# Layer 1's modulation: from the convolved projection to the first feed-forward layer

## The chip, the cores and the metric

The kernel runs on one core of a Trainium2 chip, as one program. The metric is the device time of one execution in microseconds. TensorE (PE in the profile) does the matmuls, VectorE (DVE), ScalarE (ACT) and GpSimd (POOL) work on tiles, SyncE (SP) issues most of the transfers; each runs its own list of instructions in order, and they meet at semaphores. Three runs of the kernel before took 3071.58, 3074.90 and 3075.23 us.

## The reference, cut to what matters

Two layers on x of 1024 tokens by 1024 features. Each layer makes six vectors of 1024 numbers from c, the modulation, and uses them for scales, shifts and gates:

```python
cs = jax.nn.silu(c)
for l in range(DEPTH):
    mod = cs @ ada_w[l] + ada_b[l]              # 1024 x 6144 matrix, one row
    sh1, sc1, gt1, sh2, sc2, gt2 = ...split(mod, 6)
    h = rmsnorm(x, norm_g[l, 0]) * (1.0 + sc1) + sh1
    y = parallel_mixer(h, ...) if l % 2 == 0 else fourier_mixer(h, ...)
    x = x + gt1 * rmsnorm(y, norm_g[l, 1])
    h = rmsnorm(x, norm_g[l, 2]) * (1.0 + sc2) + sh2
    y = conv_glu(h, ffn_up[l], ffn_conv[l], ffn_down[l])
    x = x + gt2 * rmsnorm(y, norm_g[l, 3])
```

`conv_glu` multiplies h by an up matrix (1024 by 5632), convolves each feature over three neighbouring tokens, takes gelu of one half times the other, and multiplies by a down matrix. Layer 0's mixer begins with a projection, part of which is convolved in the same way. The modulation of layer 1 depends on c alone; its first use is at the end of layer 0's feed-forward layer, where h of layer 1 is made.

## The kernel before, in words

The stages run one behind the other, with a barrier between them: the head of layer 0's modulation, the first norm, the projection to q, k and v (`project_qkv`, tiles `qkv_...`), the convolved projection (`project_convolved`, tiles `za_...`), attention, the recurrence, the mixer's output, the feed-forward layer 0 (`conv_glu`, tiles `cg_...`), the Fourier mixer, and the feed-forward layer 1. All matmuls of the large products take operands that are split in a high and a low part; a product is three matmuls (L304 to L306).

**A chunk of modulation.** `ModulationStream` makes 512 of the 6144 numbers at a time. SP loads 2 MB of the matrix (L171) and 2 KB of the bias (L172). VectorE adds eight rows into an accumulator of 128 by 512, one instruction per row, each behind the one before (L181). TensorE sums the 128 partitions by a matmul with a column of ones (L189; the trace shows it as two). ScalarE copies the resulting row out of PSUM (L192) and issues its store (L195). Layer 1 has twelve chunks; before the change they run in the convolved projection, three to each four tiles, with three slots for matrix, accumulator and row.

**The convolved projection.** Sixteen tiles of 128 columns. A tile's weights come in by SP, are split by ScalarE (L615) and GpSimd (L657), TensorE makes 48 matmuls, ScalarE scales the result (L620) and VectorE adds the two neighbours (L666, L669). Behind three of four tiles TensorE makes the sum of a chunk.

**The first phase of the feed-forward layer.** The up product runs over 22 pairs of a gate tile and a value tile. Pairs 0 and 1 are done plainly; each pair from 2 on is done by a scheme of seven products (items 0 to 6) of 12 matmuls each, with sums of weights made by GpSimd and sums of products made by VectorE. Per item ScalarE splits a high part (L2287) and GpSimd a low part (L2401); three buffers take turns, so a split for an item can be made once the item three before it is done. GpSimd also makes four sums of weights per pair (L2412, L2414, L2418, L2423). ScalarE copies the first product out of PSUM (L2350); VectorE adds the parts (L2494, L2497, L2503, L2506, L2508, L2511, L2513). For each of the two tiles ScalarE scales (L2311) and VectorE convolves (L2451, L2454); then ScalarE takes gelu (L2315) and VectorE multiplies (L2460), both in the pair behind. SP stores the product (L2221) and loads the weights of the pair after next (L2217), 1 MB a pair.

The order on each engine is written out by hand, pair by pair. On ScalarE of a pair it is: copy of item 0's product, two splits, gelu, three splits, L2311 of the value tile, two splits, L2311 of the gate tile; the splits are always those of three items ahead. The second phase of the layer, the down product, uses memory that the split features of the first have left.

Of the kernel before, what the change touches and what calls it, by code (L numbers as in the profile page):

```python
# [14 lines left out]
P = 128  # L15
D = 1024
# [138 lines left out]
class ModulationStream:  # L155
# [3 lines left out]
    def __init__(self, nc, s, slots, consts):  # L159
        self.nc, self.slots = nc, slots  # L160
        self.silu, self.ones = consts["silu"], consts["ones"]
        self.w, self.bpad, self.acc = s.sb("mw", [P, slots, KT, CHUNK]), s.sb("mb", [P, slots, CHUNK]), s.sb("macc", [P, slots, CHUNK])
        self.row = s.sb("mrow", [1, slots, CHUNK])
        self.ps = s.ps("mps", [P, 2, CHUNK])
# [31 lines left out]


# [112 lines left out]
def project_qkv(nc, mix_in, h_hi, h_lo, consts, rope_cos, rope_sin, qk_d, v_d, ada_w, ada_b, mod_d):  # L310
# [6 lines left out]
    with ExitStack() as ctx:  # L317
# [18 lines left out]
        ms = ModulationStream(nc, s, 2, consts)  # L336
# [219 lines left out]
def project_convolved(nc, mix_in, conv_cols, h_hi, h_lo, z_d, ada_w, ada_b, mod_d, consts):  # L556


    M = 4 * WA // P
    B = 4  # L560
    w_v = mix_in[0].rearrange("(t p) (m c) -> m p t c", p=P, c=P)
    with ExitStack() as ctx:
# [10 lines left out]
        CI = 6 * D // CHUNK * B // M  # L573
        ms = ModulationStream(nc, s, CI, consts)
# [3 lines left out]
        def _(sp):  # L578
            def load_chunk(e, r):
                ms.load(sp, ada_w[1].rearrange("(t p) (e n) -> e p t n", p=P, n=CHUNK)[bass.ds(e, 1)].rearrange("o p t n -> p (o t) n"),  # L580
                        ada_b[1].rearrange("(e n) -> e n", n=CHUNK)[bass.ds(e, 1)], r)

# [11 lines left out]
            sp.wait_ge(ms.pad_clear, 1)  # L594
            for r in range(CI):
                load_chunk(r, r)
# [14 lines left out]
        def _(act):  # L611
# [11 lines left out]
            def chunk_out(i, r):  # L623
                act.wait_ge(ms.sum_done, i * CI + (r + 1 + CI))
                act.wait_ge(ms.stored[r], i * 16 + 16)
                ms.copy_row(r % 2, r)
                act.wait_ge(ms.row_done, i * CI + (r + 2))
                ms.store(act, mod_d[1].rearrange("(e n) -> e n", n=CHUNK)[bass.ds(i * CI + r, 1)], r)

            def turn(i, last):  # L630

                for j in range(B):
# [9 lines left out]
            for r in range(CI):  # L642
                act.sem_inc(ms.stored[r], 16)
            act.sem_inc(ms.row_done, 1)
# [4 lines left out]
            for r in range(CI):  # L649
                act.wait_ge(ms.stored[r], 16 + 16 * M // B)  # L650
# [9 lines left out]
        def _(dve):  # L660
            ms.clear()
            dve.sem_inc(conv_done, 2)
            with dve.Fori(0, M // B) as i:
                for j in range(B):
# [6 lines left out]
                    if j < CI:  # L671
                        dve.wait_ge(ms.loaded[j], i * 32 + 32)
                        dve.wait_ge(ms.sum_done, i * CI + (j + 1))
                        for k in range(KT):
                            ms.add_row(dve, i * CI + j, j, k)

        @block.tensor
        def _(pe):
            def add_up(i, r):
                pe.wait_ge(ms.acc_done, i * CI + (r + 1))  # L680
                pe.wait_ge(ms.row_done, i * CI + (1, 1, 2)[r])
                ms.add_up(r % 2, r)

            pe.sem_inc(ms.sum_done, CI)
            pe.sem_inc(mm_done, 2)
            with pe.Fori(0, M // B) as i:
                for j in range(B):
# [8 lines left out]
                    if j >= 1:  # L696
                        add_up(i, j - 1)
# [1389 lines left out]
def conv_glu(nc, name, up_w, down_w, conv_cols, h, consts, x_src, x_dst, gate_row, norm_row, columns, act_d):  # L2087
# [26 lines left out]
    with ExitStack() as ctx:  # L2114
# [25 lines left out]
        block = s.block()  # L2140

# [70 lines left out]
        def _(sp):  # L2212
# [25 lines left out]
            load_up(1)  # L2238
            for g in range(NG - 1):
# [725 lines left out]
```

## Time and profile before

| what | us |
|---|---|
| median of three runs | 3074.9 |
| the profiled execution, its own time | 3071.72 |
| its span, first to last instruction | 3069.9 |
| TensorE busy | 2658.7 (87%) |
| VectorE busy | 1577.3 (51%) |
| ScalarE busy | 1129.5 (37%) |
| GpSimd busy | 979.2 (32%) |

The mean granted TensorE clock is 0.931 of full speed. The page gives busy shares for the whole span; the share within one stage is read from the view of stretches, and an engine's busy time says nothing by itself on who waits for whom. Matmuls overlap in the records (one is shown as 0.39 us and the next starts 0.23 us after it), so for TensorE the distance between starts is what counts.

### The profile page before, as it was taken

How to read it: one execution, taken by the hardware profiler on the slowest of the kernel's cores; microseconds unless marked ns; L12 is line 12 of the kernel's file. 1: busy time of each engine (PE TensorE's matmuls, PEld its weight loads, DVE VectorE, ACT ScalarE, POOL GpSimd, SP SyncE). 2: the span in 40 equal slices, each digit the busy share in tenths (PEclk: the TensorE clock that was granted, in tenths of full speed). 3: DMA queues.
4: the chain of work that ended last, by engine and by line, in shares of the span. 5: the costliest groups of instructions: out<-in, count | busy, mean ns of one | idle time of the engine just before them, and what ended most of it. 6: DMA issues, size and time to landing. Idle time of an engine off the chain costs nothing. (4 is left out here: it accounts for less than half of the span.)

```text
span 3069.9 us, 55055 instructions
## 1 busy us (share of the span) xinstructions
PE 2658.7 (87%) x23104; PEld 2154.1 (70%) x23104; DVE 1577.3 (51%) x2253; ACT 1129.5 (37%) x1774; POOL 979.2 (32%) x660
## 2 busy tenths in 40 slices
PE   2698997965789989558899999999778899999998
PEld 1576775731789889347688888877556688888887
DVE  4463664503555454416555556445626555556445
ACT  2211224523434333224344444445324344444434
POOL 0411111003212111142577775000131577775000
PEclk9799998987899999769899999999879899999999
DMA  4555745046311310332222223754032222223654
GB/s 167 161 179 175 240 171 149 16 148 245 93 44 47 83 44 4 117 118 83 70 84 85 85 83 131 245 170 148 30 96 83 75 88 85 83 83 135 236 187 143
DMA packets 301852, 361.14 MB, mean 118 GB/s; under 512 B 31652, under 2 KB 227585, under 8 KB 301613
## 3 DMA queue, kind: packets, MB, share of 16 engines
q1 hardware_dynamic: 291966, 351.38, 35.1%
q10 hardware_dynamic: 9648, 6.34, 0.6%
q8 instruction: 179, 2.93, 0.4%
q14 instruction: 59, 0.48, 0.1%
HBM read 282.12 MB, written 75.55 MB: 117 GB/s over the span
## 5 line engine op out<-in xcount | busy, mean ns | idle before, releaser
L2401 POOL TENSOR_TENSOR cg_u_lo<-cg_u_raw,cg_u_hi 128x512 fp32r<-128x512 f32 x216 | 329.3, 1533 | 136.4 <-ACT cg_u_hi L2287 136.4
L304 PE MATMUL cg_ps<-m_hi,cg_u_hi 128*128 128x512 f32 x844 | 331.3, 393 | 33.0 <-POOL cg_u_lo L2401 28.7
L306 PE MATMUL cg_ps<-m_hi,cg_u_lo 128*128 128x512 f32 x844 | 330.8, 392 | 0.0
L305 PE MATMUL cg_ps<-m_lo,cg_u_hi 128*128 128x512 f32 x808 | 316.0, 391 | 0.0
L2287 ACT ACTIVATE cg_u_hi<-cg_u_raw 128x512 fp32r<-128x512 f32 x216 | 132.1, 629 | 386.5 <-PE cg_ps L306 234.1
L304 PEld LDWEIGHTS cg_ps<-m_hi,cg_u_hi 128*128 128x128 f32 x844 | 159.9, 189 | 68.2 <-POOL cg_u_lo L2401 29.5
L304 PE MATMUL cg_ps<-over_y_tx,cg_u_hi 128*128 128x512 f32 x480 | 186.7, 389 | 0.0
L305 PE MATMUL cg_ps<-over_y_tx,cg_u_hi 128*128 128x512 f32 x480 | 186.7, 389 | 0.0
L306 PE MATMUL cg_ps<-over_y_tx,cg_u_lo 128*128 128x512 f32 x480 | 186.7, 389 | 0.0
L306 PEld LDWEIGHTS cg_ps<-m_hi,cg_u_lo 128*128 128x128 f32 x844 | 159.7, 189 | 33.6
L2451 DVE SCALAR_TENSOR_TENSOR cg_z<-cg_ps,top_conv_f,cg_z 128x1023 f32<-128x1023 f32 x88 | 112.9, 1283 | 133.8 <-ACT cg_z L2311 133.8
L305 PEld LDWEIGHTS cg_ps<-m_lo,cg_u_hi 128*128 128x128 f32 x808 | 152.9, 189 | 31.8
L2702 POOL TENSOR_TENSOR m_lo<-fft_over_f_f,m_hi 128x1024 fp32r<-128x1024 f32 x8 | 18.8, 2352 | 332.8 <-ACT m_hi L2695 332.8
L2401 POOL TENSOR_TENSOR cg_u_lo<-cg_u_s,cg_u_hi 128x512 fp32r<-128x512 f32 x80 | 103.8, 1298 | 63.0 <-ACT cg_u_hi L2287 63.0
L1517 POOL TENSOR_TENSOR rw_kd<-rw_kd,rw_kx 128x512 f32<-128x512 f32 x16 | 23.6, 1475 | 304.7 <-ACT rw_kd L1465 304.7
L2454 DVE SCALAR_TENSOR_TENSOR cg_z<-cg_ps,top_conv_f,cg_z 128x1023 f32<-128x1023 f32 x88 | 112.9, 1283 | 3.1
L304 PE MATMUL za_ps<-h_hi,za_w_hi 128*128 128x512 f32 x256 | 101.7, 397 | 11.3 <-POOL za_w_lo L657 11.3
L657 POOL TENSOR_TENSOR za_w_lo<-za_w_raw,za_w_hi 128x1024 fp32r<-128x1024 f32 x16 | 38.3, 2394 | 227.7 <-ACT za_w_hi L615 227.7
L2311 ACT ACTIVATE cg_z<-cg_ps,top_conv_f 128x1024 f32<-128x1024 f32 x88 | 98.2, 1116 | 20.9 <-DVE cg_ps L2508 11.6
L306 PEld LDWEIGHTS cg_ps<-over_y_tx,cg_u_lo 128*128 128x128 f32 x480 | 90.1, 188 | 18.8
L305 PEld LDWEIGHTS cg_ps<-over_y_tx,cg_u_hi 128*128 128x128 f32 x480 | 90.1, 188 | 18.7
L304 PEld LDWEIGHTS cg_ps<-over_y_tx,cg_u_hi 128*128 128x128 f32 x480 | 90.1, 188 | 18.6
(416 smaller groups left out, 6691.8 us busy)
## 6 DMA issues: line engine op xcount, KB each, us to landing
cg_u_raw<-in_ffn_up SPq DMA_DIRECT2D x88, 512.0 KB, 5.3
cg_u_raw<-in_ffn_down SPq DMA_DIRECT2D x64, 512.0 KB
za_mw<-in_ada_w SPq DMA_DIRECT2D x12, 2048.0 KB
over_f_d_raw<-in_ffn_down SPq DMA_DIRECT2D x48, 512.0 KB
scr_act<-cg_z SPq DMA_DIRECT2D x44, 512.0 KB, 2.7
qkv_mw<-in_ada_w SPq DMA_DIRECT2D x8, 2048.0 KB
mod_w<-in_ada_w SPq DMA_DIRECT2D x8, 1024.0 KB
za_w_raw<-in_mix_in SPq DMA_DIRECT2D x16, 512.0 KB, 4.3
```

Source lines behind the costliest of these rows:

```text
L304: nc.tensor.matmul(out, a_hi, b_hi, start=first, stop=False)
L305: nc.tensor.matmul(out, a_hi, b_lo, start=False, stop=False)
L306: return nc.tensor.matmul(out, a_lo, b_hi, start=False, stop=last)
L657: nc.gpsimd.tensor_tensor(w_lo[:, j % 2], w_raw[:, j], w_hi[:, j % 2].bitcast(F32), ALU.subtract).then_inc(lo_done, 1)
L1517: TT_(kd[g][:, :, :], kd[g][:, :, :], kx[g][:, :, :], ALU.mult).then_inc(f_kd[g], 1)
L2287: A(u_hi[:, n % RING], source(g, i), ACT.Copy).then_inc(uhi_done, 1)
L2311: A(z[:, x, :], both(g, x), ACT.Copy, scale=conv_cols[:, 1, g + x * FT:g + x * FT + 1]).then_inc(mid_done, 1)
L2401: G.tensor_tensor(u_lo[:, n % RING], source(g, i), u_hi[:, n % RING].bitcast(F32), ALU.subtract).then_inc(ulo_done, 1)
L2451: V.scalar_tensor_tensor(z[:, x, 1:S], both(g, x)[:, 0:S - 1], conv_cols[:, 0, c:c + 1], z[:, x, 1:S], ALU.mult, ALU.add).then_inc(left_do ...
L2454: V.scalar_tensor_tensor(z[:, x, 0:S - 1], both(g, x)[:, 1:S], conv_cols[:, 2, c:c + 1], z[:, x, 0:S - 1], ALU.mult, ALU.add).then_inc(con ...
L2702: G.tensor_tensor(h_lo[:, g, :], f32[:, g % 2, :], h_hi[:, g, :].bitcast(F32), ALU.subtract).then_inc(f_lo_done, 1)
```

## The change

The twelve chunks of layer 1's modulation leave `project_convolved` and go to the feed-forward layer 0, with one slot in place of three. Chunk c has its eight rows in pair 3 + floor(1.5 c), that is in pairs 3, 4, 6, 7, 9, 10 and so on to 19, four rows behind the product L2460 and four behind the value tile's convolution. Its sum stands on TensorE in the pair behind, after item 4; the copy and the store stand on ScalarE in that pair after gelu. The next chunk's load is issued by SP once all eight rows are added. The buffers lie in memory that the split features leave free and that the down weights take later; so the first loads of the down phase wait for the last store. The bias buffer is cleared once, in pair 1. Layer 1's feed-forward layer gets no chunks.

```diff
-        CI = 6 * D // CHUNK * B // M
-        ms = ModulationStream(nc, s, CI, consts)
...
-                    if j:
-                        sp.wait_ge(ms.acc_done, i * CI + j)
-                        load_chunk(i * CI + (CI + j - 1), j - 1)
...
-                    if j >= 2:
-                        chunk_out(i, j - 2)
-                chunk_out(i, CI - 1)
...
-                    if j < CI:
-                        dve.wait_ge(ms.loaded[j], i * 32 + 32)
-                        dve.wait_ge(ms.sum_done, i * CI + (j + 1))
-                        for k in range(KT):
-                            ms.add_row(dve, i * CI + j, j, k)
...
-                    if j >= 1:
-                        add_up(i, j - 1)
...
+        MC = 6 * D // CHUNK if mods else 0
+        if mods:
+            ada_w, ada_b, mod_row = mods
+            ms = ModulationStream(nc, s, 1, consts, h["mods"] + (ps[1][:, 3:4, :],))
+
+        def pair_of(c):
+            return PLAIN + 1 + 3 * c // 2
...
+            def load_chunk(c):
+                if c:
+                    sp.wait_ge(ms.acc_done, c)
+                else:
+                    sp.wait_ge(ms.pad_clear, 1)
...
             for g in range(NG - 1):
                 if g:
                     store_act(g - 1)
                 if g + 2 < NG:
                     load_up(g + 2)
+                for c in range(MC):
+                    if g == (pair_of(c - 1) if c else PLAIN):
+                        load_chunk(c)
             if PLAIN < NG:
                 sp.wait_ge(tlo_done, 4)
+            if mods:
+                sp.wait_ge(ms.stored[0], 16 * MC)
             for q in range(3):
                 load_part(q)
...
+            def chunk_out(c):
+                act.wait_ge(ms.sum_done, c + 1)
+                if c:
+                    act.wait_ge(ms.stored[0], 16 * c)
+                ms.copy_row(0, 0)
+                act.wait_ge(ms.row_done, c + 1)
+                ms.store(act, mod_row[c * CHUNK:(c + 1) * CHUNK].rearrange("(o n) -> o n", o=1), 0)
...
+                    for c in range(MC):
+                        if g == pair_of(c) + 1:
+                            chunk_out(c)
                     for i in range(2, 5):
                         ahead(n + i + RING)
                     middle(g, VAL)
...
+            def chunk_rows(g, rows):
+                for c in range(MC):
+                    if g == pair_of(c):
+                        if rows[0] == 0:
+                            dve.wait_ge(ms.loaded[0], 32 * (c + 1))
+                            if c:
+                                dve.wait_ge(ms.sum_done, c)
+                        for k in rows:
+                            ms.add_row(dve, c, 0, k)
...
+                    chunk_rows(g, range(0, KT // 2))
                     dve.wait_ge(umm_done, n + 4)
...
                     convolve(g, VAL)
+                    chunk_rows(g, range(KT // 2, KT))
                     dve.wait_ge(umm_done, n + 6)
...
                 times(bank(g, VAL, 0), n + 4, *of_t(3)).then_inc(umm_done, 1)
+                for c in range(MC):
+                    if g == pair_of(c) + 1:
+                        pe.wait_ge(ms.acc_done, c + 1)
+                        if c:
+                            pe.wait_ge(ms.row_done, c)
+                        ms.add_up(0, 0)
                 pe.wait_ge(ulo_done, n + 6)
```

ScalarE in one pair of layer 0's first phase, before. `cg_u_hi` is a split, `cg_z<-cg_z` is gelu, `cg_z<-cg_ps` is L2311, `cg_m` the copy of item 0's product:

```order
L2350 ACTIVATE cg_m<-cg_ps 128x512
L2287 ACTIVATE cg_u_hi<-cg_u_s 128x512
L2287 ACTIVATE cg_u_hi<-cg_u_raw 128x512
L2315 ACTIVATE cg_z<-cg_z 128x1024
L2287 ACTIVATE cg_u_hi<-cg_u_raw 128x512
L2287 ACTIVATE cg_u_hi<-cg_u_s 128x512
L2287 ACTIVATE cg_u_hi<-cg_u_raw 128x512
L2311 ACTIVATE cg_z<-cg_ps,top_conv_f 128x1024
```

The same engine in a pair with a sum, now; `mods_over_f_mrow` is the chunk's row (the same statements stand on other lines):

```order
L2340 ACTIVATE cg_m<-cg_ps 128x512
L2269 ACTIVATE cg_u_hi<-cg_u_s 128x512
L2269 ACTIVATE cg_u_hi<-cg_u_raw 128x512
L2297 ACTIVATE cg_z<-cg_z 128x1024
L190 ACTIVATE mods_over_f_mrow<-cg_ps 1x512
L193 DMA scr_mod<-mods_over_f_mrow 1x512
L2269 ACTIVATE cg_u_hi<-cg_u_raw 128x512
L2269 ACTIVATE cg_u_hi<-cg_u_s 128x512
L2269 ACTIVATE cg_u_hi<-cg_u_raw 128x512
L2293 ACTIVATE cg_z<-cg_ps,top_conv_f 128x1024
```

The copy and the store of the row have come between gelu and the three splits for item 5, item 6 and the next pair's item 0.

VectorE in a pair with rows, now, from the product `cg_z<-cg_z` on (before, the same list without the rows that name `mods_over_f_macc`):

```order
L2453 TENSOR_TENSOR cg_z<-cg_z 128x1024
L179 SCALAR_TENSOR_TENSOR mods_over_f_macc<-mods_over_f_mw,top_silu,mods_over_f_mb 128x512
L179 SCALAR_TENSOR_TENSOR mods_over_f_macc<-mods_over_f_mw,top_silu,mods_over_f_macc 128x512 x3
L2510 TENSOR_TENSOR cg_u<-cg_ps,cg_u 128x512
L2513 TENSOR_TENSOR cg_ps<-cg_ps,cg_u 128x512
L2515 TENSOR_TENSOR cg_ps<-cg_ps,cg_u 128x512
L2444 SCALAR_TENSOR_TENSOR cg_z<-cg_ps,top_conv_f,cg_z 128x1023
L2447 SCALAR_TENSOR_TENSOR cg_z<-cg_ps,top_conv_f,cg_z 128x1023
L179 SCALAR_TENSOR_TENSOR mods_over_f_macc<-mods_over_f_mw,top_silu,mods_over_f_macc 128x512 x4
L2519 TENSOR_TENSOR cg_ps<-cg_ps,cg_m 128x512
L2521 TENSOR_TENSOR cg_ps<-cg_ps,cg_u 128x512
L2444 SCALAR_TENSOR_TENSOR cg_z<-cg_ps,top_conv_f,cg_z 128x1023
```

Four rows now stand ahead of the adds for which ScalarE's first L2311 of the pair waits, and four ahead of those for which its second waits.

## Rows read from the trace of the kernel before

**Rows 1.** Stretches: from:to, length, then busy us, granted clock, DMA share, GB/s

```profile
core 0: us, PE busy (x) PEld busy (x) DVE busy (x) ACT busy (x) POOL busy (x), PEclk, DMA share, GB/s
278.00:470.00 192.00, 190.12 (x792) 145.29 (x792) 118.13 (x127) 37.32 (x41) 36.39 (x16) 0.99 0.61 208
1520.00:1890.00 370.00, 370.00 (x1634) 306.38 (x1633) 216.87 (x234) 156.48 (x217) 289.35 (x213) 1.00 0.27 85
```

**Rows 2.** TensorE's timeline, convolved projection: start, us, instruction

```profile
290.94 0.39 PE L304 MATMUL za_ps<-h_hi,za_w_hi 128*128 128x512 f32 x1
...
443.55 0.39 PE L306 MATMUL za_ps<-h_hi,za_w_lo 128*128 128x512 f32 x1
443.87 1.02 PE L189 MATMUL za_mps<-za_macc,top_ones 128*1 128x512 f32 x2
...
456.87 0.50 PE L304 MATMUL za_ps<-h_hi,za_w_hi 128*128 128x512 f32 x1
```

**Rows 3.** ScalarE's timeline, end of the convolved projection (ACTq: its issues)

```profile
469.11 0.57 ACT L192 ACTIVATE za_mrow<-za_mps 1x512 f32<-1x512 f32 x1
...
469.70 0.24 ACTq L195 DMA_DIRECT2D scr_mod<-za_mrow  x1
470.04 0.59 ACT L192 ACTIVATE za_mrow<-za_mps 1x512 f32<-1x512 f32 x1 [0.37 <-ACT za_mrow L192]
```

**Rows 4.** ScalarE's timeline, pair 6 (brackets: idle before, ended by)

```profile
1596.29 1.15 ACT L2287 ACTIVATE cg_u_hi<-cg_u_raw 128x512 fp32r<-128x512 f32 x2 [3.18 <-POOL cg_u_raw L2418]
...
1599.42 0.60 ACT L2350 ACTIVATE cg_m<-cg_ps 128x512 f32<-128x512 f32 x1 [0.87 <-PE cg_ps L306]
1599.91 0.62 ACT L2287 ACTIVATE cg_u_hi<-cg_u_s 128x512 fp32r<-128x512 f32 x1
...
1604.92 0.63 ACT L2287 ACTIVATE cg_u_hi<-cg_u_raw 128x512 fp32r<-128x512 f32 x1 [1.14 <-PE cg_ps L306]
...
1611.03 1.12 ACT L2311 ACTIVATE cg_z<-cg_ps,top_conv_f 128x1024 f32<-128x1024 f32 x1
1615.33 1.15 ACT L2287 ACTIVATE cg_u_hi<-cg_u_raw 128x512 fp32r<-128x512 f32 x2 [3.19 <-POOL cg_u_raw L2418]
```

**Rows 5.** TensorE's timeline, pair 6: the first matmul of item 5

```profile
1610.10 0.39 PE L304 MATMUL cg_ps<-m_hi,cg_u_hi 128*128 128x512 f32 x1
```

**Rows 6.** GpSimd's timeline, pair 6

```profile
1605.63 2.20 POOL L2401 TENSOR_TENSOR cg_u_lo<-cg_u_raw,cg_u_hi 128x512 fp32r<-128x512 f32 x1 [0.17 <-ACT cg_u_hi L2287]
1608.40 1.28 POOL L2401 TENSOR_TENSOR cg_u_lo<-cg_u_s,cg_u_hi 128x512 fp32r<-128x512 f32 x1 [0.57 <-ACT cg_u_hi L2287]
1609.86 1.30 POOL L2412 TENSOR_TENSOR cg_u_s<-cg_u_raw 128x512 f32<-128x512 f32 x1 [0.17 <-POOL cg_u_lo L2401]
```

**Rows 7.** VectorE's timeline, pair 6

```profile
1605.47 1.22 DVE L2460 TENSOR_TENSOR cg_z<-cg_z 128x1024 f32<-128x1024 f32 x1
...
1610.30 0.70 DVE L2508 TENSOR_TENSOR cg_ps<-cg_ps,cg_u 128x512 f32<-128x512 f32 x1 [1.30 <-PE cg_ps L306]
...
1613.50 1.28 DVE L2454 SCALAR_TENSOR_TENSOR cg_z<-cg_ps,top_conv_f,cg_z 128x1023 f32<-128x1023 f32 x1
```

**Rows 8.** Timelines of VectorE and GpSimd: rows beside splits, and rows alone

```profile
169.29 10.91 DVE L181 SCALAR_TENSOR_TENSOR qkv_macc<-qkv_mw,top_silu,qkv_macc 128x512 f32<-128x512 f32 x7
...
169.69 12.87 POOL L423 TENSOR_TENSOR qkv_w_lo<-qkv_w_raw,qkv_w_hi 128x512 fp32r<-128x512 f32 x8 [50.34 <-ACT qkv_w_hi L376]
...
449.11 5.48 DVE L181 SCALAR_TENSOR_TENSOR za_macc<-za_mw,top_silu,za_macc 128x512 f32<-128x512 f32 x7
```

**Rows 9.** TensorE's timeline after two long waits, and the stretches behind them

```profile
2116.77 0.47 PE L304 MATMUL cg_ps<-m_hi,cg_u_hi 128*128 128x512 f32 x1 [2.94 <-DVE cg_u_lo L2470]
...
2136.07 0.47 PE L304 MATMUL cg_ps<-over_f_d_hi,cg_a_hi 128*128 128x512 f32 x1 [2.94 <-DVE cg_a_lo L2470]
...
2117.90:2121.20 3.30, 3.30 (x10) 2.52 (x9) 1.70 (x4) 1.47 (x3) 0.00 (x0) 0.50 0.93 288
2136.10:2158.00 21.90, 21.90 (x101) 18.16 (x102) 10.01 (x17) 9.82 (x18) 0.00 (x0) 1.00 0.09 31
```

More of the change, by code:

```diff
@@ L155, with __init__ @@
 class ModulationStream:
-    def __init__(self, nc, s, slots, consts):
+    def __init__(self, nc, s, slots, consts, room):
         self.nc, self.slots = nc, slots
         self.silu, self.ones = consts["silu"], consts["ones"]
-        self.w, self.bpad, self.acc = s.sb("mw", [P, slots, KT, CHUNK]), s.sb("mb", [P, slots, CHUNK]), s.sb("macc", [P, slots, CHUNK])
-        self.row = s.sb("mrow", [1, slots, CHUNK])
-        self.ps = s.ps("mps", [P, 2, CHUNK])
+        self.w, self.bpad, self.acc, self.row, self.ps = room
         self.pad_clear, self.link, self.acc_done, self.sum_done, self.row_done = (s.sem(n) for n in (
@@ L195, in store, with modulation_room @@
         act.dma_start(dst, self.row[:, slot, :]).then_inc(self.stored[slot], 16)
+def modulation_room(s, slots):
+    return (s.sb("mw", [P, slots, KT, CHUNK]), s.sb("mb", [P, slots, CHUNK]), s.sb("macc", [P, slots, CHUNK]),
+            s.sb("mrow", [1, slots, CHUNK]))
 def norm_to_features(nc, name, x_src, norm_row, mod_row, at, consts, h_hi, h_lo):
@@ L593, in _ @@
                 load(j, j)
-            sp.wait_ge(ms.pad_clear, 1)
-            for r in range(CI):
-                load_chunk(r, r)
             with sp.Fori(0, M // B - 1) as i:
@@ L621, in middle @@
                                      scale=conv_cols[:, 1, bass.ds(i * B + j, 1)]).then_inc(mid_done, 1)
[L623 to L628, printed above, removed]
             def turn(i, last):
@@ L637, in turn @@
                     middle(i, j)
-                    if j >= 2:
-                        chunk_out(i, j - 2)
-                chunk_out(i, CI - 1)
-            for r in range(CI):
-                act.sem_inc(ms.stored[r], 16)
-            act.sem_inc(ms.row_done, 1)
             split(0, 0)
@@ L648, in _ @@
             turn(M // B - 1, True)
-            for r in range(CI):
-                act.wait_ge(ms.stored[r], 16 + 16 * M // B)
         @block.gpsimd
@@ L2238, in _ @@
             load_up(1)
+            def load_chunk(c):
[3 more added lines that the diff above has]
+                    sp.wait_ge(ms.pad_clear, 1)
+                ms.load(sp, ada_w.rearrange("(t p) (e n) -> e p t n", p=P, n=CHUNK)[c],
+                        ada_b[c * CHUNK:(c + 1) * CHUNK].rearrange("(o n) -> o n", o=1), 0)
             for g in range(NG - 1):
@@ L2483, in _ @@
                         low_sum(3, 4)
+                        if mods:
+                            dve.wait_ge(tlo_done, 4)
+                            ms.clear()
                     convolve(g, VAL)
@@ L2853, in tables, with glu_layer @@
     }
[L2856 removed]
+def glu_layer(nc, l, a, gate_row, columns, consts, h, x_src, x_dst, act_d, mods=None):
     conv_glu(nc, f"cg{l}", a["ffn_up"][l], a["ffn_down"][l], consts["conv_f"][:, l], h, consts, x_src, x_dst,
[L2858 removed]
+             gate_row, a["norm_g"][l, 3], columns, act_d, mods)
 def build(nc, a, tab, out, dbg=()):
@@ L2926, in build @@
             with ExitStack() as octx:
+                h["mods"] = modulation_room(Scope(nc, octx, "mods_over_f"), 1)
+            with ExitStack() as octx:
                 fs = Scope(nc, octx, "fft_over_f")
@@ L2942, in build @@
                     else:
-                        glu_layer(nc, 0, a, gate(0, 5), (a["norm_g"][1, 0], mod[1], 0), consts, h, scr["x1"], scr["x2"], scr["act"])
+                        glu_layer(nc, 0, a, gate(0, 5), (a["norm_g"][1, 0], mod[1], 0), consts, h, scr["x1"], scr["x2"], scr["act"],
+                                  (a["ada_w"][1], a["ada_b"][1], mod[1]))
                         fourier(nc, tab, h["y"], h_hi, h_lo, fft_room)
```

19 lines of the change are left out of this document (4 added, 15 removed).

## The prediction

> **What bounds the kernel now.** I read the stretches first, then the waits, then single engines. In the convolved projection (278 to 470 us) TensorE is busy 190.12 of 192 us at a granted clock of 0.99; in the first phase of the first feed-forward layer (1520 to 1890 us) it is busy 370.00 of 370 us at 1.00 [rows 1]. The reader is to see that TensorE sets the end in both places and waits for nobody in the second, so whatever makes it wait there is added to the time in full. The other engines have room only on average: VectorE 216.87, ScalarE 156.48, GpSimd 289.35 of 370 us [rows 1].
>
> All numbers are set against the profiled execution: span 3069.9 us, own time 3071.7 us, which is 3.2 us under the median of the runs shown (3074.9 us).
>
> I call the seven products of a pair items 0 to 6. A pair takes 19.04 us (the same two splits start at 1596.29 and at 1615.33 [rows 4]), so an item of 12 matmuls takes 2.72 us and a matmul 0.2267 us. In pair 6, item 5 starts at 1610.10 [rows 5]; item 1 of the next pair is then due at 1618.26 and its item 3 at 1623.70.
>
> **What the removal gives.** In the convolved projection 12 sums by ones stand between tiles of 48 matmuls. The second tile starts at 290.94 and the last at 456.87 [rows 2]: 165.93 us for 14 tiles, which alone would take 14 x 48 x 0.2267 = 152.3 us. The 11 sums between them cost 13.6 us, about 1.24 each: the twelfth comes after the last tile, beside the last convolution. The 96 row instructions, 12 loads and 12 copies there lie beside TensorE's work and give nothing more; the stage's first load is issued ahead of the modulation's and does not move. Gain: 13.6 us.
>
> **What the addition costs: the sum.** Twelve sums now stand behind item 4 of a pair without a gap. The trace of before has no such place, so I take it together from neighbours. A sum ends 1.34 us after the start of the last matmul ahead of it (443.55, then 443.87 + 1.02 [rows 2]). Let S be that end. ScalarE's copy of the row, with its store, stands *ahead* of the split that item 5 needs, and it waits for S; all of ScalarE's splits, and behind them GpSimd's low parts, are queued behind it. From the copy's start to ScalarE's next instruction is 0.93 us (469.11 to 470.04, with the store at 469.70 [rows 3]); hand-over 0.1; from a split's start to GpSimd's start 0.71 (1604.92 [rows 4], 1605.63 [rows 6]); the low part 1.28 (1608.40 [rows 6]); hand-over 0.05. Item 5 starts at S + 3.1, that is 4.4 us after the last matmul of item 4 instead of 0.23. Before, the same split ran at 1604.92 [rows 4], 5.2 us ahead of its use: the ring of three buffers gave that cover, and the copy takes it away. 4.2 us each, 12 times: 50.4 us. Bounds: 1.24 us each, the price in the projection, if the split did not stand behind the copy; 4.6 us if the low part also meets a row instruction.
>
> **What the addition costs: the rows.** Each chunk puts two groups of four row instructions on VectorE. Alone a row takes 0.78 us (seven in 5.48 [rows 8]). Beside GpSimd's splitting it does not: seven rows took 10.91 us while eight GpSimd instructions took 12.87 us [rows 8], so both advance at about 1.6 us. In this phase GpSimd is nearly always at work.
>
> The Trainium skill, page "SBUF — State Buffer", section "Who interferes with whom", says that a VectorE instruction with two SBUF inputs and a GpSimd instruction that reads SBUF shut each other out for a whole instruction. By that rule a step would be the two durations alone, 0.78 + 1.28 = 2.06 us, and not the 1.6 us of [rows 8]; with about nine such steps in three pairs it would add some 25 us to the sum below. I keep the row.
>
> A walk through pair 6 as the first of two row pairs. The product L2460 ends at 1606.69 [rows 7]; GpSimd, held up by it, runs 1605.63 to 1607.83 and goes on at 1608.40 and 1609.86 [rows 6]. Four rows at 1.6 end at 1613.1. Three adds of 0.7 end at 1615.2; before, L2508 ended at 1611.00 [rows 7]. ScalarE's L2311, at 1611.03 before [rows 4], starts at 1615.25, and the two splits behind it at 1616.4 instead of 1615.33 [rows 4]: item 1 is 0.2 us late. The convolution ends 3.75 us after L2311's start (1611.03 to 1613.50 + 1.28 [rows 4, 7]), so at 1619.0; four more rows, one beside GpSimd, take 3.4; two adds 1.4: 1623.8. ScalarE's second L2311 takes 1.12, the L2350 copy 0.5 ahead of the split (1599.42, 1599.91 [rows 4]); split and low part 2.0 as above. Item 3 of the next pair starts at 1627.5 instead of 1623.70: 3.8 us per first pair.
>
> In the second row pair the first row also waits for S, since the one accumulator is still being summed. From S: rows 4.0, adds 2.1, L2311 and convolution 3.75, rows 5.2, adds 1.4, L2311 and copy 1.6, split and low part 2.0: 20.1. Five items from S + 3.1 are due at S + 16.7, so 3.4 us are lost; a low part meeting a row at item 5 has lost some 0.4 of that already, which leaves 3.0 and puts 0.4 on the six sums. Six first and six second pairs: 6 x (3.8 + 3.0 + 0.4) = 43.2 us. Lower bound 0 (rows in VectorE's free time: it was idle for 153 of 370 us); upper 34 more, if all sixteen rows of two pairs, and not nine, went at 1.6 instead of 0.78.
>
> **The clock.** After a wait of 2.94 us TensorE's granted clock fell to 0.50 (1.2 GHz) from 2117.9 to 2121.2; after another of 2.94 us it stayed at 1.00 (2.4 GHz) [rows 9]. The first cost 1.65 us. The change makes about 18 waits of 3 us or more (one of 3.6 and two of 3.1 in three pairs). Half of them at 1.65: 14.9 us; bounds 0 and 29.7.
>
> **Hidden.** A 2 MB chunk at the 208 GB/s of the projection [rows 1] takes 10 us; it is issued when a chunk's last row is done and is next read after S of the following pair, 11 us later, or a pair after that. On SP the store of the product and the next 1 MB of weights stand behind that wait; both come after it in time anyway. At the end the first down loads wait for the last stored row, behind them the store of pair 20; they are wanted by ScalarE in pair 21, a pair later. I take 0 for both, with 16 us if loads came late in all six.
>
> **Sum.** 3071.7 - 13.6 + 50.4 + 43.2 + 14.9 = 3166.6 us.
>
> **Rivals.** (a) *Only the copy costs*: rows fit VectorE's gaps and the clock holds. 3071.7 - 13.6 + 50.4 = 3108.5 us. For it: VectorE's 153 idle us. Against: the instructions that wait for its adds stand on ScalarE ahead of splits.
> (b) *The clock falls after every long wait*: 3166.6 + 14.8 = 3181.4 us, up to 3200 with late chunks. For it: the waits here are longer than 2.94 us. The Trainium skill, page "TensorE: Matmul & The Clock Gate", section "HAM oscillation — how this bites in real kernels", describes a kernel whose clock drops in each wait between bursts; of the two waits in [rows 9] one agrees.
> (c) *Not slower*: the low part of item 5 is ready whatever ScalarE waits for, and TensorE pays for the sum alone. 12 x 1.24 = 14.9 us against the 13.6 us taken from the projection: 3073.0 us. It decides where the split of item 5 starts at least 2.0 us before that item is due; behind a copy that waits for S it starts 1.0 us after S, and item 5 is due at S. To come out faster the sum would also have to fall into a wait of TensorE, and [rows 1] show none.
>
> **Chances.** Forecast 0.62, (a) 0.17, (b) 0.16, (c) 0.05. Range 3105 to 3200 us: from (a) to the end of (b). A difference of 0.2% (6 us) is about what a measurement here can tell; the three runs differ by 3.7 us. Only (c) is not slower: faster 0.02, within 0.2% 0.03, slower 0.95.
>
> **What would show it.** After: tiles of the projection 10.9 us apart throughout; 12 sums in the feed-forward phase, each followed by a TensorE wait of about 3 us ending with GpSimd's low part; a copy that waits for TensorE for several us ahead of a split; rows of 1.6 us beside GpSimd; a wait at item 3 after each row pair; stretches at 0.50 in this phase, which had none. Wrong if TensorE has no wait behind the sums, or if the second feed-forward layer, which does not change, moves by more than 2 us.

## The result, and the profile after

The kernel after takes 3185.58 us (median of four runs, 3185.16 to 3187.87) against 3073.58 us for the kernel before (four runs, 3071.58 to 3075.23): a ratio of 1.0366, interval 1.0348 to 1.0384. It is 112 us slower. One further execution of the kernel before, taken beside e6 to e9, lasted 4664.69 us at a granted clock of 0.61 and is not used. The profiled execution of the kernel after took 3185.37 us, with a span of 3183.6 us and a mean granted TensorE clock of 0.912 (0.931 before). The first part of its page, busy time of each engine over the span:

```profile
PE 2706.1 (85%) x23104; PEld 2182.1 (69%) x23104; DVE 1622.6 (51%) x2253; ACT 1125.3 (35%) x1774; POOL 978.5 (31%) x660
```

VectorE is busy for 45 us more than before, TensorE for 47 us, ScalarE and GpSimd for no more; no engine has become full, so the 112 us are waits and pace, and they have to be looked for in one stage.

Where the 113.7 us between the two spans (3069.9 and 3183.6) lie, from the start of each stage's first matmul to that of the next boundary (for the projection and for feed-forward layer 1: to the last matmul):

| stage | before, us | after, us | difference |
|---|---|---|---|
| convolved projection | 189.15 | 176.56 | -12.6 |
| feed-forward layer 0, first phase | 427.01 | 554.27 | +127.3 |
| its second phase | 270.5 | 270.5 | 0.0 |
| feed-forward layer 1 | 666.57 | 665.99 | -0.6 |
| all else | | | -0.4 |

First the stretches of the kernel after: the projection and the middle of the first phase, as in [rows 1], then three short ones, which belong to TensorE's waits.

```profile
core 0: us, PE busy (x) PEld busy (x) DVE busy (x) ACT busy (x) POOL busy (x), PEclk, DMA share, GB/s
282.00:453.00 171.00, 171.00 (x756) 141.52 (x754) 38.49 (x30) 29.99 (x29) 33.65 (x14) 1.00 0.26 83
1520.00:1990.00 470.00, 403.50 (x1546) 311.57 (x1545) 324.83 (x315) 147.92 (x212) 271.36 (x199) 0.90 0.35 115
1558.45:1561.86 3.41, 3.41 (x9) 2.66 (x9) 3.18 (x4) 1.06 (x1) 2.20 (x2) 0.50 0.58 219
1568.69:1575.52 6.83, 5.97 (x14) 4.71 (x15) 5.58 (x6) 1.62 (x2) 6.53 (x5) 0.50 0.49 132
1596.00:1602.80 6.80, 5.81 (x14) 4.56 (x15) 2.85 (x3) 1.63 (x3) 6.41 (x6) 0.50 0.52 146
```

In the first phase TensorE was busy 370.00 of 370 us at a clock of 1.00; now it is busy 403.50 of 470 us at 0.90. Both its waiting and its pace are new. The three short rows are at 0.50, which is 1.2 GHz.

The same three places in TensorE's timeline (start, us, instruction; in brackets the idle time before it and what ended it). The pattern repeats every three pairs, six times in the phase; one period takes 78.45 us on average and took 57.12.

```profile
1558.23 0.62 PE L307 MATMUL cg_ps<-over_y_tx,cg_u_hi 128*128 128x512 f32 x1 [3.35 <-POOL cg_u_lo L2394]
...
1565.52 1.02 PE L187 MATMUL cg_ps<-mods_over_f_macc,top_ones 128*1 128x512 f32 x2
1569.55 0.80 PE L307 MATMUL cg_ps<-m_hi,cg_u_hi 128*128 128x512 f32 x1 [3.02 <-POOL cg_u_lo L2394]
...
1587.29 0.50 PE L307 MATMUL cg_ps<-over_y_tx,cg_u_hi 128*128 128x512 f32 x1 [1.03 <-POOL cg_u_lo L2394]
...
1596.99 0.79 PE L307 MATMUL cg_ps<-m_hi,cg_u_hi 128*128 128x512 f32 x1 [3.02 <-POOL cg_u_lo L2394]
```

A wait of 3.35 us in front of item 3 behind the first row pair, one of 3.02 us in front of item 5 behind the sum at 1565.52, a short one in front of item 3 behind the second row pair, and the second sum's 3.02 us. In this execution every wait of 3 us has a stretch at 0.50 with it (18 of 18). The short wait is about 1.0 us in four of the six periods and 2.24 us in the last two, where the stretch behind the first sum lasts 3.4 us instead of 6.8.

ScalarE behind the sum, where [rows 4] show a split 5.2 us ahead of its use:

```profile
1566.58 0.59 ACT L190 ACTIVATE mods_over_f_mrow<-cg_ps 1x512 f32<-1x512 f32 x1 [7.02 <-PE cg_ps L187]
1567.19 0.24 ACTq L193 DMA_DIRECT2D scr_mod<-mods_over_f_mrow  x1
1567.53 0.63 ACT L2269 ACTIVATE cg_u_hi<-cg_u_raw 128x512 fp32r<-128x512 f32 x1 [0.37 <-ACT mods_over_f_mrow L190]
```

The copy waits 7.02 us for the sum; the split that item 5 needs can only follow. GpSimd's low part of it ran from 1568.23, and TensorE went on at 1569.55.

VectorE and GpSimd in the first row pair, which answer [rows 6 to 8]:

```profile
1537.01 1.78 DVE L179 SCALAR_TENSOR_TENSOR mods_over_f_macc<-mods_over_f_mw,top_silu,mods_over_f_mb 128x512 f32<-128x512 f32 x1
1538.82 5.22 DVE L179 SCALAR_TENSOR_TENSOR mods_over_f_macc<-mods_over_f_mw,top_silu,mods_over_f_macc 128x512 f32<-128x512 f32 x3
...
1540.26 1.53 POOL L2405 TENSOR_TENSOR cg_u_s<-cg_u_raw 128x512 f32<-128x512 f32 x1 [0.17 <-POOL cg_u_lo L2394]
1541.88 1.62 POOL L2407 TENSOR_TENSOR cg_u_raw<-cg_u_raw 128x512 f32<-128x512 f32 x1
1543.45 1.74 POOL L2394 TENSOR_TENSOR cg_u_lo<-cg_u_raw,cg_u_hi 128x512 fp32r<-128x512 f32 x1
...
1566.64 0.75 DVE L179 SCALAR_TENSOR_TENSOR mods_over_f_macc<-mods_over_f_mw,top_silu,mods_over_f_mb 128x512 f32<-128x512 f32 x1 [4.91 <-PE cg_ps L187]
```

Four rows took 7.0 us where four alone took 3.1 (5.48 for seven [rows 8]). In the last line, in the second row pair, a row takes 0.75 us with the same two operands, as GpSimd is idle just then; there VectorE waits 4.91 us for the sum before its first row. The waits of the whole first phase (us in total, times, longest):

```profile
PE cg_ps L307 <- POOL cg_u_lo L2394: 82.2, 31, 15.7
ACT mods_over_f_mrow L190 <- PE cg_ps L187: 74.6, 12, 7.0
ACT cg_z L2293 <- DVE cg_ps L2521: 70.2, 12, 6.6
DVE mods_over_f_macc L179 <- PE cg_ps L187: 29.4, 6, 4.9
```

Of TensorE's 82.2 us, 15.7 are the start of the phase. What the phase lost I counted in the starts of TensorE's matmuls. Against 0.2267 us a matmul the phase lost 49.3 us around the 12 sums (the sum and the wait behind it), 33.4 us in waits elsewhere, and 44.6 us in matmuls that were slow though nothing was waited for (47.1, less the 2.6 of the kernel before): 127.3 together. The half clock held for 99.5 us of the phase; before it held for 5.4, at the start.

### The profile page after: what moved, and what is told of

The parts are those of the page before. It is cut to its first block and busy times, and to the rows that moved or that the text cites. A ratio compares the mean times of both kernels' runs of the same rounds, so it can differ in the third digit from the quotient of the medians.

```text
span 3183.6 us, 54857 instructions
## 1 busy us (share of the span) xinstructions
PE 2706.1 (85%) x23104; PEld 2182.1 (69%) x23104; DVE 1622.6 (51%) x2253; ACT 1125.3 (35%) x1774; POOL 978.5 (31%) x660
## 5 line engine op out<-in xcount | busy, mean ns | idle before, releaser
L307 PE MATMUL cg_ps<-m_hi,cg_u_hi 128*128 128x512 f32 x844 | 345.6, 409 | 69.1 <-POOL cg_u_lo L2394 64.8
L309 PE MATMUL cg_ps<-m_hi,cg_u_lo 128*128 128x512 f32 x844 | 340.2, 403 | 0.0
L308 PE MATMUL cg_ps<-m_lo,cg_u_hi 128*128 128x512 f32 x808 | 328.0, 406 | 0.0
L307 PEld LDWEIGHTS cg_ps<-m_hi,cg_u_hi 128*128 128x128 f32 x844 | 166.9, 198 | 117.8 <-POOL cg_u_lo L2394 76.8
L307 PE MATMUL cg_ps<-over_y_tx,cg_u_hi 128*128 128x512 f32 x480 | 192.6, 401 | 30.5 <-POOL cg_u_lo L2394 30.5
L309 PEld LDWEIGHTS cg_ps<-m_hi,cg_u_lo 128*128 128x128 f32 x844 | 166.8, 198 | 36.6
L308 PE MATMUL cg_ps<-over_y_tx,cg_u_hi 128*128 128x512 f32 x480 | 190.9, 398 | 0.0
L308 PEld LDWEIGHTS cg_ps<-m_lo,cg_u_hi 128*128 128x128 f32 x808 | 160.6, 199 | 33.8
L2293 ACT ACTIVATE cg_z<-cg_ps,top_conv_f 128x1024 f32<-128x1024 f32 x88 | 98.0, 1113 | 145.3 <-DVE cg_ps L2521 77.9
L2394 POOL TENSOR_TENSOR cg_u_lo<-cg_u_s,cg_u_hi 128x512 fp32r<-128x512 f32 x80 | 106.0, 1325 | 119.2 <-ACT cg_u_hi L2269 119.2
L307 PEld LDWEIGHTS cg_ps<-over_y_tx,cg_u_hi 128*128 128x128 f32 x480 | 92.6, 193 | 58.0 <-POOL cg_u_lo L2394 38.9
L639 DVE SCALAR_TENSOR_TENSOR za_z<-za_ps,top_conv_a,za_z 128x1023 f32<-128x1023 f32 x16 | 20.5, 1283 | 172.5 <-ACT za_z L609 172.5
L179 DVE SCALAR_TENSOR_TENSOR mods_over_f_macc<-mods_over_f_mw,top_silu,mods_over_f_macc 128x512 f32<-128x512 f32 x84 | 105.9, 1261 | 2.5
```

Source lines behind the costliest of these rows:

```text
L179: ins = self.nc.vector.scalar_tensor_tensor(self.acc[:, slot, :], self.w[:, slot, k, :], self.silu[:, k:k + 1], self.acc[:, slot, :] if k ...
L307: nc.tensor.matmul(out, a_hi, b_hi, start=first, stop=False)
L308: nc.tensor.matmul(out, a_hi, b_lo, start=False, stop=False)
L309: return nc.tensor.matmul(out, a_lo, b_hi, start=False, stop=last)
L639: nc.vector.scalar_tensor_tensor(z[:, j % 2, 1:S], ps[:, j % 2, 0:S - 1], conv_cols[:, 0, bass.ds(i * B + j, 1)], z[:, j % 2, 1:S], ALU.mu ...
L2293: A(z[:, x, :], both(g, x), ACT.Copy, scale=conv_cols[:, 1, g + x * FT:g + x * FT + 1]).then_inc(mid_done, 1)
```

## The experiments

All times below are single executions; the kernel before took 3071.85 us beside e1 to e4, 3072.94 beside e10 and 3072.62 beside e11 and e12; e6 to e9 are set against the same three. "The phase" is the first phase of feed-forward layer 0: 427.0 us before, 554.3 after.

**e1, ScalarE's copy behind the splits.**

```diff
+                    for i in range(2, 5):
+                        ahead(n + i + RING)
                     for c in range(MC):
                         if g == pair_of(c) + 1:
                             chunk_out(c)
-                    for i in range(2, 5):
-                        ahead(n + i + RING)
                     middle(g, VAL)
```

> ScalarE's copy and store of a chunk's row stand behind the three splits instead of ahead of them; all else as in the changed kernel. Theory (two chains: the copy ahead of the splits, and the rows that hold up the scaling of the value and gate tiles; each long wait of TensorE is followed by a stretch at half clock): the twelve waits of 3 us at item 5 go, but in the second row pair of each two the row chain then shows in full at item 3 and item 1 of the pair behind, since it runs from the sum and no longer beside the wait at item 5. So about 15 to 25 us off, near 3165 us, with waits of 3.4 us left at item 3 after both row pairs. Rival (only the copy's place counts): 12 x 3.1 us and two thirds of the slow stretches go, 70 us off, near 3115 us. Rival (loads come late): no change, 3185 us.

Measured 3149.7 us, phase 519.8: 35.9 us off, more than the theory's 15 to 25 and half of the rival's 70. The waits in front of item 5 are gone and the 12 sums cost 12.5 us instead of 49.3, 1.04 each. But the other waits, in front of items 1 and 3, grew from 33.4 to 54.7 us in all. So the copy's place makes the waits at item 5, and part of what it cost comes back at item 3: TensorE reaches it sooner, and the rows are done no sooner.

**e2, rows alone, and e3, sums alone.** e2 leaves out the sums and copies, as its expectation says, and e3 the rows. The edit of e3:

```diff
-                            if c:
-                                dve.wait_ge(ms.sum_done, c)
-                        for k in rows:
-                            ms.add_row(dve, c, 0, k)
+                        if rows[0]:
+                            dve.sem_inc(ms.acc_done, 1)
...
+                            V.memset(ms.acc[:, 0, :], 0.0).then_inc(ms.link, 1)
+                            dve.wait_ge(ms.link, 1)
```

> No sums and no copies in the feed-forward phase (a cleared row is stored in their place once, and the rows do not wait for a sum); rows and loads stay. Theory: only the row chain is left, waits at item 3 behind each row pair, with their slow stretches: 50 to 75 us over the kernel before's phase, 13 us under it in the projection, so 3110 to 3140 us. Rival (the rows fit in VectorE's free time): 3062 us. Rival (loads come late): 3185 us less the sums, above 3140 us.

> No row instructions (the accumulator is cleared once and summed twelve times); loads, sums, copies and stores stay. Theory: twelve waits of 3.0 us at item 5 and twelve sums, 50 us, with a slow stretch behind each wait: 3071.7 - 13 + 50 + 25 to 35, 3134 to 3144 us, no wait at item 3. If the clock falls behind only half of the waits: 3125 us. Rival (the sum alone counts): 3073 us.

e2: 3130.05 us, phase 495.6 (+68.6: waits 47.9, slow matmuls 20.7), with waits of 3.0 to 3.4 us in front of item 3 behind both row pairs; 10 of these 12 had a stretch at 0.50. e3: 3125.53 us, phase 493.6 (+66.6: around the sums 49.4, waits 3.8, slow matmuls 13.4). The two add to 135.2 against 127.3 for both at once, so they hide only 8 us from each other. The sums' waits in e3 are those of the kernel after, yet only six of its 12 took the clock with them, the case for which its expectation said 3125 us. TensorE's timeline, two of them:

```profile
1565.25 0.50 PE L307 MATMUL cg_ps<-m_hi,cg_u_hi 128*128 128x512 f32 x1 [3.02 <-POOL cg_u_lo L2394]
...
1632.44 0.79 PE L307 MATMUL cg_ps<-m_hi,cg_u_hi 128*128 128x512 f32 x1 [3.00 <-POOL cg_u_lo L2394]
```

The first matmul behind the wait is 0.50 us long at the full clock and 0.79 at half.

**e4, TensorE kept at work behind each sum; e9, the same in the sums alone (e3).** Twelve matmuls whose result nobody reads follow each sum:

```diff
                         ms.add_up(0, 0)
+                        pe.wait_ge(u3_done, m + 1)
+                        for j in range(12):
+                            nc.tensor.matmul(in_m7, h_hi[:, 0, 0:P], h_hi[:, 0, 0:HALF], start=True, stop=True)
```

> Behind each sum TensorE makes twelve matmuls of 512 columns whose result nobody reads, 2.7 us in the wait of 3.0 us; all else as in the changed kernel. Theory on the clock (it falls because TensorE stands idle): no stretch at 0.50 behind the sums, only those behind the waits at item 3; the item 5 waits shrink to 0.3 us and nothing else moves, so 25 to 35 us off, near 3155 us. Rival (the clock falls for another reason, such as the sums themselves): stretches at 0.50 stay, the fill takes twice as long in them, and the time stays at 3185 us or rises.

> The kernel with sums and copies but no rows (3125.5 us), with twelve matmuls in each wait behind a sum that nobody reads. Theory A (the slow stretches cost their half where no row chain runs beside them, and were hidden in the changed kernel because the row chain has its own length): stretches at 0.50 go and 11 to 15 us with them, 3111 to 3115 us. Theory B (a slow stretch costs nothing anywhere, the other engines catch up in it): no change, 3125 us.

e4: 3186.42 us, no gain. No stretch at 0.50 is left behind the sums, so the clock fell there because TensorE stood idle; the price of it in the expectation, 25 to 35 us, missed. The phase fell by 8.1 us only, to 546.2, though the time at half clock fell from 99.5 to 34.8 us. (That the total did not fall with it is made up of 1 to 4 us in stages that the edit does not touch; I found no cause for that.) TensorE's timeline of e4 in the same period:

```profile
1563.37 0.51 PE L307 MATMUL cg_ps<-over_y_tx,cg_u_hi 128*128 128x512 f32 x1 [3.37 <-POOL cg_u_lo L2394]
...
1571.59 3.01 PE L2607 MATMUL cg_ps<-m_hi 128*128 128x512 f32 x12
1574.72 0.50 PE L307 MATMUL cg_ps<-m_hi,cg_u_hi 128*128 128x512 f32 x1
```

Item 5 now runs at the full clock; item 3 of the next pair then waits 2.23 us and not 1.03. Slow matmuls cost 19.4 us instead of 44.6, but waits outside the sums rose from 33.4 to 50.1 us: most of what the clock gave was lost to the wait for the rows. e9: 3119.37 us, 6.2 under e3, with 2.9 us at half clock instead of 31.8. With the rows out of the way the clock gave something back, about half of e3's 13.4 us in slow matmuls (waits outside the sums rose from 3.8 to 7.9 us), and neither theory met it: one said 11 to 15 us, the other nothing.

**e6, rows with one operand in SBUF.** The second operand comes from PSUM, so the rows do not accumulate, and a chunk's first row waits for the copy of the last sum:

```diff
-        ins = self.nc.vector.scalar_tensor_tensor(self.acc[:, slot, :], self.w[:, slot, k, :], self.silu[:, k:k + 1],
...
+        ins = self.nc.vector.scalar_tensor_tensor(self.acc[:, slot, :], self.ps[:, 0, :], self.silu[:, k:k + 1], self.w[:, slot, k, :],
...
-                                dve.wait_ge(ms.sum_done, c)
+                                dve.wait_ge(ms.row_done, c)
```

> The rows take their second operand from PSUM instead of the accumulator in SBUF (so no running sum is made), which leaves them with one input from SBUF; the first row of a chunk waits for the copy of the chunk before, not for its sum; number, size and place of all instructions as in the changed kernel. Theory (the row chain is long because rows and GpSimd's splits shut each other out): rows of 0.78 us throughout, the wait of 3.4 us at item 3 shrinks to under 0.5, what is left is the twelve waits of 3 us at item 5, as with sums alone: 3120 to 3140 us. Rival (the chain is long because eight rows are eight rows): the waits at item 3 stay above 2 us, 3165 to 3185 us.

Measured 3123.78 us, phase 493.3, as its theory said; no wait is left at item 3, and six of 0.5 to 0.7 us stand at item 1. VectorE's rows and GpSimd's work beside them in e6:

```profile
1533.57 3.10 DVE L179 SCALAR_TENSOR_TENSOR mods_over_f_macc<-cg_ps,top_silu,mods_over_f_mw 128x512 f32<-128x512 f32 x4
...
1536.83 1.29 POOL L2406 TENSOR_TENSOR cg_u_s<-cg_u_raw 128x512 f32<-128x512 f32 x1 [0.17 <-POOL cg_u_lo L2395]
1538.21 1.29 POOL L2408 TENSOR_TENSOR cg_u_raw<-cg_u_raw 128x512 f32<-128x512 f32 x1
```

Four rows take 3.10 us instead of 7.0, and GpSimd's instructions 1.29 instead of 1.53 to 1.74. The same number of rows, on the same engine, at the same place: what made them long was the second SBUF operand beside GpSimd's work. That these rows no longer add to one another does not explain it, as the rows of the kernel after that ran beside an idle GpSimd took 0.75 us too.

**e7, one operand and the late copy; e10, that without the wait for the copy.** In e10 ScalarE copies a row of SBUF, so that the rows wait for the sum alone:

```diff
-                ms.copy_row(0, 0)
+                nc.scalar.activation(ms.row[:, 0, :], ms.bpad[32:33, 0, :], ACT.Copy).then_inc(ms.row_done, 1)
```

> The rows with one input from SBUF, and the copy behind the splits: both chains cut. Theory: only the sums themselves are left, 12 x 1.1 to 1.3 us, and a few tenths at item 3: 3071.7 - 13 + 14 + 0 to 12, 3073 to 3085 us, with no or few stretches at 0.50. Rival (something else that came with the move, such as loads, stores or the loss of VectorE's free time, costs as well): above 3095 us.

> As e7 (the rows read one operand in SBUF and one in PSUM, the copy of a sum stands behind the three splits), but ScalarE copies a row of bpad in SBUF in place of the sum, so that the next chunk's first row waits for the sum alone and not for the copy. What is left out: the rows do not accumulate, and the stored rows are not the sums. Theory (e7's surplus came from its own new wait: VectorE stood 3.98 us in front of the first row of six chunks until ScalarE's late copy, and TensorE then 2.9 us at item 3, with a stretch at half clock behind it): the six waits of 2.9 us and their half-clock stretches go, what stays are the 12 sums at about 1.04 us (12.5) and about 0.5 us in front of item 3 in six pairs (3), so the up phase takes about 443 us against 473.7 in e7 and 427.0 in the kernel before, and the kernel 3072 to 3080. Rival (the row chain is too long even with one SBUF operand, or the clock falls anyway): waits of 2 us and more stay in front of item 3, and the kernel takes 3095 to 3110.

Both theories missed, and both times are where the rivals had them: e7 took 3107.97 us and e10 3099.87. e10's theory, that e7's rest was the wait for the late copy, accounts for 8 us of it. In e10 TensorE has six waits of 2.9 us left in the phase, and VectorE waits for the sum in the six second row pairs. VectorE, then TensorE:

```profile
1555.67 3.11 DVE L179 SCALAR_TENSOR_TENSOR mods_over_f_macc<-cg_ps,top_silu,mods_over_f_mw 128x512 f32<-128x512 f32 x4 [3.36 <-PE cg_ps L188]
```

```profile
1572.52 0.50 PE L308 MATMUL cg_ps<-over_y_tx,cg_u_hi 128*128 128x512 f32 x1 [2.91 <-POOL cg_u_lo L2395]
```

VectorE's adds stand behind the rows that wait for the sum, ScalarE's L2294 behind the adds, the splits behind that: the chain that the prediction walked for the second row pair. The next two runs take that wait away.

**e11, two accumulators in turn, late copy; e12, the same with one operand in SBUF.** e11 computes everything; e12's rows do not accumulate, as in e10, and cover half of the partitions, while ScalarE copies the sum itself again. A row takes 0.76 us in e12 and 0.75 in e10. From the edit of e11:

```diff
-    return (s.sb("mw", [P, slots, KT, CHUNK]), s.sb("mb", [P, slots, CHUNK]), s.sb("macc", [P, slots, CHUNK]),
+    return (s.sb("mw", [P, slots, KT, CHUNK]), s.sb("mb", [P, slots, CHUNK]), s.sb("macc", [P, 2, CHUNK]),
...
-                            if c:
-                                dve.wait_ge(ms.sum_done, c)
+                            if c >= 2:
+                                dve.wait_ge(ms.sum_done, c - 1)
                         for k in rows:
-                            ms.add_row(dve, c, 0, k)
+                            ms.add_row(dve, c, 0, k, acc=c % 2)
...
-                        ms.add_up(0, 0)
+                        ms.add_up(0, 0, acc=c % 2)
```

> Nothing is left out. The changed kernel with the copy of a sum behind the three splits (as e1, 3149.7 us) and with two accumulators in turn, so that a chunk's first row waits for the sum before the last one and no longer for the sum that TensorE makes behind item 5 of the same pair. Theory (in e10 VectorE stood 3.36 us in front of its first row in six pairs, for the sum; that wait in VectorE's own order, and not the copy, is what was left): the six waits of VectorE go, and of TensorE's waits in front of item 3 those behind a pair with a sum and first rows get shorter; what stays is what the rows with two operands in SBUF cost by themselves (3130.05 without sums) and 12 sums at 1.04 us, 12.5 together, so 3139 to 3146. Rival (VectorE's wait for the sum costs nothing, since the rows by themselves are as late): within 2 us of e1, 3148 to 3152.

> As e10 (copy behind the three splits, rows with one operand in SBUF and one in PSUM, 3099.87 us), with two accumulators in turn, so that no row waits for a sum of the same pair. What is left out: the rows do not accumulate and cover partitions 64 to 127 alone, so the stored rows are not the modulation. Theory: VectorE's waits of 3.36 us in front of the first rows were the whole cause of the six waits of 2.91 us on TensorE and of their stretches at half clock; all three go, the up phase is 427.0 plus 12 sums at 1.04 us and little else, 440 to 447 us (468.7 in e10), and the kernel takes 3071 to 3080. Rival (the lateness has another cause, such as the second four rows in the same pair): waits of over 2 us in front of item 3 stay, and the kernel takes 3095 to 3103.

e11: 3126.03 us, 23.7 under e1, and 13 to 20 better than its theory said: that priced the rows by e2, where both row pairs lost 3.0 to 3.4 us, while here the second lost 2.1 to 2.8 in five periods and 0.7 in one; waits outside the sums came to 38.5 us against 47.9, slow matmuls to 15.1 against 20.7. e12: 3075.75 us, as expected, 24.1 under e10. Its phase as one stretch, and TensorE's longest wait in that:

```profile
1465.00:1905.00 440.00, 437.54 (x1877) 346.75 (x1876) 322.54 (x349) 182.60 (x249) 312.62 (x225) 1.00 0.41 136
```

```profile
1754.30 0.50 PE L310 MATMUL cg_ps<-over_y_tx,cg_u_hi 128*128 128x512 f32 x1 [0.73 <-POOL cg_u_lo L2397]
```

With waits of 0.73 us at most (0.2 in four of six periods) the clock holds at 1.00 and the phase takes 446.2 us: 427.0, 12.5 for the sums, and 6.7 more.

**e8, one load for all chunks.** Only the first chunk is loaded, and all rows read it.

```diff
-                    if g == (pair_of(c - 1) if c else PLAIN):
+                    if c == 0 and g == PLAIN:
                         load_chunk(c)
...
-                            dve.wait_ge(ms.loaded[0], 32 * (c + 1))
+                            dve.wait_ge(ms.loaded[0], 32)
```

> Only the first chunk's 2 MB are loaded and all twelve chunks add those; everything else as in the changed kernel. Theory: loads are hidden, within 4 us of the changed kernel, 3185 us. Rival (late loads, or the transfers beside the weights' loads, cost part of it): 10 us or more faster, 3175 us or less.

Measured 3187.92 us against 3185.58, phase 552.2: leaving out 22 of the 24 MB of loads gains nothing, so they lie beside other work. In e8 the long waits are those of the kernel after, and 16 of the 18 had a stretch at 0.50.

**The whole difference in steps.** Taken off one after the other, from the kernel after to the kernel before:

| step | us | difference | the same step elsewhere |
|---|---|---|---|
| after | 3185.6 | | |
| e1: copy behind the splits | 3149.7 | -35.9 | e6 to e7: -15.8 |
| e11: two accumulators | 3126.0 | -23.7 | e10 to e12: -24.1 |
| e12: one operand in SBUF | 3075.8 | -50.3 | e1 to e10: -49.8 |
| before (beside e12) | 3072.6 | -3.2 | |

The steps of e11 and e12 are worth the same whichever comes first. Two of the comparisons are not pure: the step to one operand also stops the rows from accumulating, and e10 copies a row of SBUF. The last row holds the sums on TensorE with 6.7 us of small change, 19.2 us in the phase, against what the rest of the kernel gained, above all the projection. That e6 to e7 is smaller fits that in both the rows also wait for the copy, later in e7; going without that wait in e10 gave 8 us of it back. So even with every wait taken away the move is no gain: a sum costs TensorE 1.04 us there and 1.24 us in the projection. No run here beats the kernel before; e11 is the best that computes everything, 53 us slower.

## Why the prediction was right, and where it missed

The forecast was 3166.6 us (3105 to 3200), slower; measured were 3185.6. The sign, the place and the two chains of waits held; the figure was 19 us low. The clock's term was 29.7 us too small, and the rows' term, 9.8 too large, hid a third of that.

*The removal, 13.6 us.* Right. The projection's second tile starts at 289.97 and the last at 442.29, 152.32 us for 14 tiles, where [rows 2] give 165.93: 13.6 us less. The stage as a whole gained 12.6, since the half clock at its start now lasted over 13 matmuls and not over seven.

*The sums, 50.4 us.* Right: 49.3, and the mechanism as told, item 5 behind a copy that waits for the sum (3.02 us of wait behind a sum). e1 shows that it is ScalarE's order that makes it, e3 that it needs no rows.

*The rows, 43.2 us.* The waits outside the sums came to 33.4 us: 3.35 behind a first row pair where 3.8 was worked out, and 1.03 behind four of the second ones where 3.0 was. The second is smaller since the slow matmuls of items 5 and 6 gave the rows more time: where the slow stretch was the short one (the last two periods) it is 2.24, with the clock held (e4) 2.23, and in e8 1.14 behind a stretch of 6.8 us and 2.2 behind each of the five of 3.4 us. The rate of 1.6 us a row beside GpSimd, from [rows 8], was 1.75 in the first row pair. The Trainium skill, page "SBUF — State Buffer", section "Who interferes with whom", says that the contention comes from the second SBUF input and is an exclusive lock. On the first e6 agrees (0.78 us a row with one SBUF input). On the second the trace does not: with a full lock a step would be 0.75 + 1.29 = 2.04 us, an estimate, and the trace has 1.75.

*The clock, 14.9 us.* This is the step that failed: "Half of them at 1.65". All 18 waits of 3.0 us or more had a stretch at 0.50 in the profiled execution, eight of them 3.4 us long and ten 6.8 us, and the slow matmuls cost 44.6 us, three times the term. [rows 9] showed one wait of 2.94 us that took the clock and one that did not, and a stretch of 3.3 us; the half and the 1.65 came from those two. In e3, which has two waits of 3.0 us in a period, the half was right (six of 12); in the kernel after, which has three, it was not. The number of waits does not decide it: e2 also has two long ones in a period, and there it was 10 of 12; e8, with the waits of the kernel after, had 16 of 18. What decides stays open, as no run changed it alone.

The terms by their measured sizes: 49.3 + 33.4 + 44.6 = 127.3 where 50.4 + 43.2 + 14.9 = 108.5 were forecast; 29.7 us too little for the clock, 9.8 too much for the rows, 1.1 too much for the sums. They are not independent prices: e4 took away two thirds of the time at half clock and the phase gave back 8.1 us. Its waits outside the sums were 50.1 us, more than the 43.2 forecast for the rows, and its phase was still 119.2 us over the kernel before. So with most of the half clock gone the forecast's 108.5 would have been too low as well, by the rows' term and what was left of the slow matmuls. The other three executions of the kernel after fit this: they were granted a mean clock of 0.916 to 0.918 against 0.912, and were no faster (3185.16 to 3187.87 us against 3185.37).

*Hidden loads, 0.* Right (e8).

*The rivals.* (b), the clock falling after every long wait, is what happened, and its 3181.4 us lies nearest. That it lies within 4.2 us is in part luck: it had the slow matmuls at 29.7 us, 14.9 too little, and the rows 9.8 too high. The Trainium skill, page "TensorE: Matmul & The Clock Gate", section "HAM oscillation — how this bites in real kernels", tells of a clock that drops in each wait between bursts; 18 of 18 waits agree here, 10 of 12 in e2 and six of 12 in e3. (a), that only the copy costs, fell: without the copy in its place e1 still lost 77.9 us. (c), not slower, decided by where item 5's split starts: at 1567.53, behind the sum that starts at 1565.52, so it fell as told. e12, which leaves work out, shows that its price for a sum was nearly right: with the copy, the accumulator and the operands changed, 3075.8 us.

Of the signs named ahead, the tiles 10.88 us apart, the wait of 3 us behind each sum, ScalarE's wait ahead of a split and feed-forward layer 1 within 2 us (0.6) all showed.

## What to carry to other kernels

Work moved beside a stage in which TensorE waits for nobody is not free because the other engines have idle time: what counts is which instruction stands ahead of which on their queues, so look at what waits behind each new instruction, put copies that wait for a result behind the work that is due next, and give an accumulator that is still being read a second buffer. Waits and the clock that falls with them are not to be added as separate prices; take one away and the other chain may show in its place. And compare what the work costs where it is with the least that it can cost where it goes (13.6 us there, 12.5 us here): where these are alike, there is nothing to win.

## What the runs showed of the hardware that was not expected

- Waits of 3.0 us or more on TensorE had a stretch at 1.2 GHz with them in 18 of 18 cases in the kernel after, in 16 of 18 in e8, in 10 of 12 in e2 and in six of 12 in e3 and in e6; waits of 2.9 us in six of six in e7 and in five of six in e10. With e3's waits filled (e9) there was none.
- A VectorE instruction with two SBUF operands beside GpSimd's work took 1.75 us a step, and one with an operand in PSUM 0.78; GpSimd's went from 1.53 to 1.74 us down to 1.29. Without that operand the kernel was 50 us shorter (e1 to e10, e11 to e12).
- Removing 65 us at half clock (e4) shortened the phase by 8 us only.
